# Moving k and v loads to ScalarE's queue, the residual into idle buffers, and pooled means between embedding tiles, in a two-layer mLSTM and pooling network on eight cores

**Profiler page.** One profiled execution on the slowest core, in us unless ns is written; L12 is line 12 of the kernel. 1 busy time (PEld: TensorE's weight loads), 2 busy tenths in 40 slices (PEclk: granted clock), 3 DMA queues, 4 the chain that ended last, 5 costly groups with the idle time before them and its releaser, 6 DMA issues.

```text
span 3972.3 us, 63655 instructions; the slowest of 8 cores (3881.8 to 3972.3 us)
## 1 busy us (share of the span) xinstructions
PE 3284.6 (83%) x17404; PEld 1624.2 (41%) x17724; DVE 1707.5 (43%) x3176; ACT 1275.5 (32%) x2520; POOL 882.4 (22%) x824
## 2 busy tenths in 40 slices
PE   7857753379788787979889798889999999999997
PEld 4424321234343343434334346644444444444443
DVE  3425532325244453525344254253544536355354
ACT  6224422233223223232322333232322324233242
POOL 3331212412122221223122121111221112112111
PEclk9978876689899898989978899999999999999999
DMA  7698999965766775666666557454535455353543
GB/s 234 185 230 183 179 173 209 181 193 179 169 202 165 219 195 185 174 201 195 147 219 185 175 162 218 155 190 148 178 122 202 151 173 171 132 193 123 180 160 105
DMA packets 198099, 708.93 MB, mean 178 GB/s; under 512 B 22928, under 2 KB 31504, under 8 KB 151184
## 3 DMA queue, kind: packets, MB, share of 16 engines
q1 hardware_dynamic: 196624, 702.74, 61.5%
q10 hardware_dynamic: 1152, 2.10, 0.1%
HBM read 600.22 MB, written 104.53 MB: 177 GB/s over the span
## 4 chain that ended last, share of the span: by engine, by line
PE 60%; DMA 20%; DVE 7%; issue 5%; ACT 4%; SPq 2%; POOL 2%; DVEq 0%; ACTq 0%; POOLq 0%
PE ps L658 44%; PE ps L702 9%; DMA wscr<-sb 7%; DMA hscr<-sb 5%; PE ps L660 3%; DMA sb<-xT 2%; DMA sb<-kscr 2%; DVE sb L1552 1%; DMA cscr<-sb 1%; DMA sb<-wslab 1%; DMA sb<-wscr 1%; DVE sb L1614 1%; DMA sb<-x 1%; POOL sb L1714 1%; DVE sb L1602 1%
## 5 line engine op out<-in xcount | busy, mean ns | idle before, releaser
L658 PE MATMUL ps<-sb 128*128 128x512 bf16 x9906 | 2318.2, 392 | 164.1 <-DVE sb L1564 37.9
L658 PEld LDWEIGHTS ps<-sb 128*128 128x128 bf16 x10140 | 1006.3, 100 | 1392.5 <-issue 350.2
L1576 DVE TENSOR_SCALAR sb<-ps 128x512 f32<-128x512 f32 (+1 forms) x512 | 351.7, 691 | 744.3 <-PE ps L658 690.9
L1214 ACT ACTIVATE sb<-sb 128x512 bf16<-128x512 f32 (+1 forms) x512 | 320.0, 629 | 643.6 <-DVE sb L1576 642.2
L1172 ACT ACTIVATE sb<-sb 128x512 f32<-128x512 f32 (+2 forms) x343 | 211.2, 618 | 968.9 <-DVE sb L1590 627.3
L702 PE MATMUL ps<-sb 128*128 128x512 bf16 (+2 forms) x2534 | 508.8, 352 | 9.5 <-DVE sb L1588 3.3
L1772 POOL TENSOR_TENSOR sb<-sb 128x512 f32<-128x512 f32 (+2 forms) x196 | 246.6, 1258 | 542.0 <-ACT sb L1172 539.4
L702 PEld LDWEIGHTS ps<-sb 128*128 128x128 bf16 x2608 | 227.8, 101 | 267.2 <-issue 52.5
L1714 POOL CAST sb<-sb 128x1024 bf16<-128x1024 f32 x152 | 160.7, 1057 | 764.3 <-DMA wscr<-sb 759.2
L1588 DVE TENSOR_TENSOR sb<-ps,sb 128x512 f32<-128x512 f32 (+1 forms) x128 | 88.6, 692 | 533.2 <-PE ps L658 444.9
L1769 POOL TENSOR_TENSOR sb<-sb 128x512 f32<-128x512 f32 (+2 forms) x49 | 61.4, 1253 | 832.8 <-ACT sb L1172 832.8
(11 more groups left out here) (183 smaller groups left out, 2616.9 us busy)
## 6 DMA issues: line engine op xcount, KB each, us to landing
sb<-wscr SPq DMA_DIRECT2D x364, 1024.0 KB, 5.9
sb<-wslab SPq DMA_DIRECT2D x180, 512.0 KB, 7.8
wscr<-sb SPq DMA_DIRECT2D x180, 256.0 KB, 6.9
sb<-x SPq DMA_DIRECT2D x64, 512.0 KB, 5.0
sb<-xT SPq DMA_DIRECT2D x112, 256.0 KB, 9.3
sb<-hscr SPq DMA_DIRECT2D x64, 256.0 KB, 5.8
out<-sb SPq DMA_DIRECT2D x64, 256.0 KB, 3.3
hscr<-sb SPq DMA_DIRECT2D x56, 256.0 KB, 7.0
```

The source lines that it names most:

```text
L658: return pe.matmul(PS[0:M, b, 0:T], lhsT=lhsT, rhs=rhs[:, 0:T], start=start, stop=stop)
L1214: act.activation(h1T[m][:, 0:T], rt[n % 2][:, 0:T], AF.Square).then_inc(act_sb.tick(("h1", l, b, m), ("rt", n)))
L1576: dve.tensor_scalar(wide(rt[n % 2], T), of(key), 0.0, None, ALU.max).then_inc(dve_free.tick(key))
```

**Timings so far.**

| quantity | value |
|---|---|
| time, median of 3 runs | 3965.52 us (3961.89 to 4266.53) |
| profiled execution: its own time | 3973.91 us |
| profiled execution: span of the slowest core (4) | 3972.3 us |
| spans of the eight cores | 3881.8 to 3972.3 us |
| TensorE matmuls busy | 3284.6 us, 83% |
| VectorE busy | 1707.5 us, 43% |
| ScalarE busy | 1275.5 us, 32% |
| GpSimd busy | 882.4 us, 22% |
| DMA traffic | 708.93 MB, mean 178 GB/s |

**Task.**

```python
for i in range(2):                                  # D_MODEL 1024, BATCH 4, SEQ 8192
    xn = rmsnorm(h, norm_mix[i])
    mix = mlstm_mixer(xn) if i == 0 else pool_mixer(xn)
    h = h + mix
    h = h + square(relu(rmsnorm(h, norm_mlp[i]) @ w1[i])) @ w2[i]        # D_FF 4096
    gate = sigmoid(rmsnorm(h, norm_ple[i]) @ ple_gate_w[i] + b[i])
    h = h + gate * (p[i] @ ple_w[i])                                     # PLE_DIM 256
return rmsnorm(h, norm_final)

# mlstm_mixer: u = xn @ w_in -> q, k, v, o, gates; a scan over chunks of 128 tokens, 4 heads,
# forward and backward in time (h_fwd + h_bwd); per chunk:
#   s = (q k^T) * d;  num = s v + inter * (q C);  den = sum(s) + inter * (q n)
#   C = decay * C + (w * v)^T k;  n = decay * n + w^T k
# then a norm per head, * sigmoid(o), @ w_out
# pool_mixer: u = xn @ w_in; means over windows of 2, 4, 8, 16 tokens, minus u;
#   a product per group, * scale, @ w_out
```

**Patch.**

- Loads of k, v and C of a chunk ("kv", issued by SyncE) become "kl" (k) and "vl" (v and C), issued by ScalarE. k of chunk c+2 is asked for right behind DC of chunk c; before, k of chunk c+1 went out with v and C at S of chunk c, once OB of chunk c-1 was done. Step K of the next chunk moves ahead of DC.
- The residual x of block i is loaded into buffers of the MLP's hidden layer (idle after its second product) instead of into hbuf; for block 0 into hbuf as before, but x for the mixer goes to the region of hL[0]. VectorE's sum reads it there and writes hbuf; it now waits for the store of the block before.
- Between the eight "A" products stand 2 weight jobs each instead of 4; later steps take more of them. GpSimd converts the weights of a job three steps after their load was asked for instead of two, in the same step of the plan in which SyncE stores them.
- The first three weights of the ring and the mixer's x of block 0, with its conversion, move from behind the own chunks to their start and between them; the gate steps move within the own chunks.
- The pooled means of layer 1's block b+1 stand between the embedding tiles of block b (those of block 0 in layer 0's last block) instead of all eight at the head of the block. ScalarE evicts all eight; before, VectorE evicted four of them.

```diff
@@ -138,7 +138,7 @@
         P += cast(1)
     after = {0: [("Gc", 0)], 1: [("Gt", 0)], 2: [("Gb", 0)], 3: [("Gc", 1)], 4: [("Gt", 1)], 5: [("Gb", 1)]}
     for f in range(8):
-        P += [("A", f)] + after.get(f, []) + cast(4)
+        P += [("A", f)] + after.get(f, []) + cast(2)
     P += [("Cst",)]
     ready, weighted, stored = [32] + groups[1], [], []
 
@@ -154,37 +154,39 @@
                 out += [("KW", weighted[-1])]
         return out
 
+    P += [("ring0",)] + [("xl", 0, c) for c in range(8)]
+    early = [[("xm", 0, c)] for c in range(8)]
     P += states(1)
     for j in range(2, 9):
         for idx, c in enumerate(groups[j]):
-            P += [("J2a", c, n)]
-            if j > 2 and idx < 2:
+            late = j > 2
+            P += [("J2a", c, n)] + ([("Gt", j - 1)] if late and idx == 1 else [])
+            P += [("J2b", c, n)] + X(n + 2) + [("kvst", before)]
+            if late and idx < 2:
                 P += [("Gc", j - 1)] if idx == 0 else [("Gb", j - 1)]
-            P += [("J2b", c, n)] + X(n + 2) + [("kvst", before)]
             before = c
             n += 1
-            if j > 2 and idx == 0:
-                P += [("Gt", j - 1)]
-            if j > 2 and idx == 1:
+            if late and idx == 2:
                 ready += groups[j - 1]
             P += states(2 if len(ready) + len(weighted) > 3 else 1)
             P += cast(1)
+            if j > 2 and early:
+                P += early.pop(0)
         P += [("Gs", j)]
-    P += [("kvst", before), ("mixinit",), ("ring0",)]
-    P += [("xl", 0, c) for c in range(8)] + [("xr", 0, m) for m in range(8)]
-    P += [("xm", 0, c) for c in range(8)]
-    P += [("Gc", 8)] + states(2) + [("Gt", 8)]
+    P += [("kvst", before), ("mixinit",)]
+    P += [("xr", 0, m) for m in range(8)]
+    qo0 = qo(0)
+    tail = [[("Gc", 8)], states(1) + cast(1), [("Gt", 8)] + states(1) + cast(1), [("Gb", 8)] + states(1) + cast(1)]
     ready += groups[8]
-    qo0 = qo(0)
-    tail = [[("Gb", 8)]]
     while ready or weighted:
         tail += [states(1) + cast(1)]
-    tail += [[("fwd",)]] + [[("kv", 0)], [("wm", 0)]]
+    tail += [[("fwd",), ("kl", 0), ("vl", 0), ("kl", 1)], [("wm", 0)]]
     P += spread(qo0, tail)
-    P += cast(5)
-    for g in mixer(0):
+    P += cast(8)
+    for k, g in enumerate(mixer(0)):
         P += g + cast(1)
-    P += [("xl", 1, c) for c in range(8)]
+        if k == 8:
+            P += [("xl", 1, c) for c in range(8)]
     for i in range(NBLK):
         P += l0(i, cast)
     assert state["cast"] == len(CASTS) + 3, state
@@ -210,15 +212,19 @@
         c = 4 * i + ch
         out.append([("S", c)])
         if ch + 1 < n:
-            out[-1] += [("kv", c + 1), ("wm", c + 1)]
+            out[-1] += [("vl", c + 1), ("wm", c + 1)]
         if ch > 0:
             out[-1] += [("HG", i, c - 1)]
             out.append([("HT", i, c - 1)])
         out.append([("OF", c)])
+        if ch + 1 < n:
+            out.append([("K", c + 1)])
         if c < NOWN - 1:
             out.append([("DC", c)])
-        if ch + 1 < n:
-            out.append([("K", c + 1), ("kw", c + 1)])
+            if ch + 1 < n:
+                out[-1] += [("kw", c + 1)]
+            if ch + 2 < n:
+                out[-1] += [("kl", c + 2)]
         out.append([("OB", c), ("HN", i, c)])
     c = 4 * i + n - 1
     return out + [[("HG", i, c)], [("HT", i, c)]]
@@ -263,7 +269,7 @@
     if i + 1 < NBLK:
         head = w1[:6] + [("nsum", "mlp", 0, i)] + w1[6:10]
         P += spread(head, [[("xm", i + 1, c)] for c in range(8)])
-        P += spread(qo(i + 1), [[("kv", 4 * i + 4)], [("wm", 4 * i + 4)]] + [cast(1) for _ in range(4)])
+        P += spread(qo(i + 1), [[("kl", 4 * i + 4), ("vl", 4 * i + 4), ("kl", 4 * i + 5)], [("wm", 4 * i + 4)]] + [cast(1) for _ in range(6)])
         fill = mixer(i + 1)
         mixed = [s for g in fill[-1:] for s in g]
         fill = [g + cast(1 if k % 3 == 0 else 0) for k, g in enumerate(fill[:-1])]
@@ -271,8 +277,7 @@
         P += spread(w1[10:] + w2, fill)
         if i + 2 < NBLK:
             moved[-1] = [("xl", i + 2, c) for c in range(8)]
-        for m in range(8):
-            moved.setdefault(min(m + 1, 7), []).append(("xr", i + 1, m))
+        moved[-1] = [("xr", i + 1, m) for m in range(8)] + moved.get(-1, [])
     else:
         P += spread(w1[:6] + [("nsum", "mlp", 0, i)] + w1[6:10], [])
         fuse = []
@@ -283,6 +288,7 @@
         fill = [[("p", 0, i), ("grpload",)] + [("hl", b, c) for b in range(2) for c in range(8)]]
         fill += [[("an", 0, c)] for c in range(8)] + a_tiles(0) + [[("an", 1, c)] for c in range(8)]
         P += spread(w1[10:], fill) + spread(w2, fuse + a_tiles(1))
+        moved = {m: [("mean", 0, m)] for m in range(8)}
     return P + spread(ple_tiles(0, i, mixed, moved), [])
 
 
@@ -298,7 +304,7 @@
 
 
 def l1(b):
-    P = [("mean", b, m) for m in range(8)]
+    P = []
     for m in range(8):
         if m % 4 == 0:
             P += [("slab", "po%d" % (m // 4))]
@@ -321,7 +327,8 @@
     P += spread(w2, [])
     if b + 2 <= NBLK:
         P += [s for g in a_tiles(b + 2) for s in g]
-    return P + spread(ple_tiles(1, b), [])
+    moved = {m: [("mean", b + 1, m)] for m in range(8)} if b + 1 < NBLK else {}
+    return P + spread(ple_tiles(1, b, (), moved), [])
 
 
 def build(known):
@@ -529,7 +536,7 @@
         assert xf_off <= xs_off and top[0] <= xf_end
         h1T = sbs(32, TW, BF16)
         h1_off = top[0] - 32 * 1056
-        x0 = [at_off(xf_off + 2048 * i, 512, F32) for i in range(6)]
+        xrs = [at_off(h1_off + 2112 * i, TW, F32) for i in range(8)]
         xst = [at_off(h1_off + 1056 * (20 + 2 * i), TW, F32) for i in range(6)]
         sacc = sb(TW, F32)
         ssb = at_off(tri_off, TW)
@@ -597,8 +604,11 @@
         order_X = list(range(NOWN, NCH)) + [c for g in own_groups() for c in g]
         def xs_buf(i, c):
             if i == 0:
-                return x0[c % 6]
+                return hL[0][:, c, :]
             return xs[c] if c < 2 else xst[c - 2]
+
+        def xr_buf(i, m):
+            return hbuf[:, m, :] if i == 0 else xrs[m]
 
         def xf_slot(n):
             return n % 3 if n < NOTH else n % 2
@@ -638,6 +648,7 @@
             if kind == "mlp":
                 return dve_free.at(("wout", b, c) if l == 0 else ("po", b, c))
             return dve_sb.at(("h2" if kind == "ple" else "h3", l, b, c))
+
 
 
         def pe_program(pe):
@@ -1125,6 +1136,23 @@
                 evac(("o", i, j, ch), og[ch][0:nt, j * 512:(j + 1) * 512], AF.Sigmoid,
                      src=PS[0:nt, tile_at[("o", i, j, ch)][0], :], scale=rc[0:nt, c:c + 1])
 
+            def kl(c):
+                if c < 2:
+                    act.wait_ge(*psum_full.at(("A", 7)))
+                    act.wait_ge(*pool_sb.at(("xm", 0, 7)))
+                else:
+                    act.wait_ge(*psum_full.at(("dn", c - 2)))
+                act.wait_ge(*k_out[c % 8].at(("k", c)))
+                act.dma_start(out=kb[c % 2], in_=kscr[c]).then_inc(k_in[c % 2].tick(("k", c)), 16)
+
+            def vl(c):
+                if c >= 2:
+                    act.wait_ge(*psum_full.at(("O", c - 2, 1, 1)))
+                act.wait_ge(*v_out[c % 8].at(("v", c)))
+                act.dma_start(out=vb[c % 2], in_=vscr[c]).then_inc(v_in[c % 2].tick(("v", c)), 16)
+                act.wait_ge(*c_out[c % 2].at(("c", c)))
+                act.dma_start(out=Cb[c % 2], in_=cscr[c]).then_inc(c_in[c % 2].tick(("c", c)), 16)
+
             def K(c):
                 evac(("K", c), kT[c % 2], AF.Copy, src=bank(6).bitcast(BF16)[:, 0:512])
 
@@ -1273,13 +1301,12 @@
                          scale=rcA[b % 2][0:nt, ch:ch + 1])
 
             def mean(b, m):
-                if m % 2 == 0:
-                    if b == 0:
-                        act.wait_ge(*pool_sb.at("casts"))
-                        act.wait_ge(*cast_out[m // 2 % 2].at(last_cast(m // 2 % 2)))
-                    evac(("mean", b, m), yT[m], AF.Copy)
-
-            steps = dict(X=X, J1=J1, J2a=J2a, J2b=J2b, G1s=G1s, G1n=G1w, A=A, Cst=Cst, Gs=Gs, Gb=Gb, ST=ST, fwd=fwd, q=q, o=o, K=K, OF=OF, HN=HN,
+                if b == 0:
+                    act.wait_ge(*pool_sb.at("casts"))
+                    act.wait_ge(*cast_out[m // 2 % 2].at(last_cast(m // 2 % 2)))
+                evac(("mean", b, m), yT[m], AF.Copy)
+
+            steps = dict(X=X, J1=J1, J2a=J2a, J2b=J2b, G1s=G1s, G1n=G1w, A=A, Cst=Cst, Gs=Gs, Gb=Gb, ST=ST, fwd=fwd, q=q, o=o, kl=kl, vl=vl, K=K, OF=OF, HN=HN,
                          HT=HT, wout=wout, nsum=nsum, w1=w1, w2=w2, pg=pg, pw=pw_, fuse=fuse, an=an, ncol=ncol, pi=pi, mean=mean,
                          po=po)
             for s in PLAN:
@@ -1561,7 +1588,9 @@
                 T = width(i)
                 dve.wait_ge(*psum_full.at(("wout", i, m)))
                 dve.wait_ge(*xr_in[m].at(("xr", i, m)))
-                dve.tensor_tensor(wide(hbuf[:, m, :], T), of(("wout", i, m)), wide(hbuf[:, m, :], T), ALU.add
```

(48 more changed lines are left out.)

**Predicted.** TensorE was taken to bound the kernel, busy for 3284.6 of 3972.3 us, with its idle time to be won. Layer 0's 85 us, its start's 70 and layer 1's 35 summed to 190 us, so 3775 us, range 3675 to 3880.

**Effect.** New time over old: 0.9556, so faster.

The kernel after takes 3786.81 us (median of 4 executions, 3777.45 to 4054.50) against 3963.70 us before: a ratio of 0.9556, 95% interval 0.9511 to 0.96, so about 176 us less. The experiments were measured in three sessions, in which the mean of the kernel before was 3968, 3956 and 3955 us, so a difference of some 10 us between two of them means little; where a ratio is given, it is to the kernel before.

What follows compares the result with a forecast made beforehand.

Steps and rivals of the forecast that it cites:

- the early requests for k: Layer 0: k asked for two chunks ahead from a second queue wins 80 of 111.5 us of TensorE's waits.
- the late load of the residual: Layer 0, sum behind the output product: 37.9 us of held banks put down to the late residual, 25 us won.
- the part ahead of layer 0: Around the start of layer 0: three waits of 114.0 us; 16 weight jobs, 12 MB, leave it, 70 us won.
- the means of layer 1: Layer 1: waits of the means on VectorE and idle time at block boundaries, 35 us won over eight blocks.
- the term of minus 20: Layer 0: 20 us of the gain return as gated head output waits and slower weight loads, with more weight jobs there.
- a higher clock: Less idle time may lift the granted clock, 0.61 to 0.88 in the idlest stretches, giving more; no size given.
- The feared way to a slower kernel: ScalarE blocks on stores landing, evicts late, some 3 us on each of 33 chunks: about 4060 us; over 2% slower 0.04.

**Why the prediction was right, and where its steps were not.**

The forecast was 3775 us in a range of 3675 to 3880; 3786.81 us was measured. Both the side and the size held. The sum was 190 us in four parts: the early requests for k, 80 us; the late load of the residual, 25; the part ahead of layer 0, 70, less 20 that come back in layer 0; and the means of layer 1, 35. Undoing one part of the change at a time gives 76, 49, 28 and 20 us, 173 us in all, against 176 us measured for the whole. The close fit is partly chance: the parts of 28 and 20 us are not clear of the intervals, and on the mean of the eight cores of the profiled executions the four differences are 89, 57, 40 and 43 us, 229 in all against 193. The total is near the forecast although three of the four parts missed by 15 to 24 us, as these misses are of both signs.

**The main cause is that k is asked for two chunks ahead.** The prediction took 80 us for the waits of TensorE on the load of k and on the weighted k that GpSimd makes from it. With the loads of k, v and C back in SyncE's queue and at their old places, and step K behind DC again, all else as after, the kernel took 3859 us, 76 more than the 3784 us of the kernel after, and TensorE's wait for k, 87.7 us in layer 0 before and without a row after, was 98.5 us again. The weighted k was counted in too, and its wait did not fall: on the mean of the cores 20.0 us before, 38.4 after. The requests did lower it (it is 55.4 us with them put back), but the weight jobs moved into layer 0 raised it by more.

**It is the early place, not the second queue, that gives most of it.** With the same early requests issued by SyncE the kernel took 3787 us, in one execution. Layer 0 took 1585.5 us from the first step K to the last after, 1601.6 with SyncE issuing early, 1676.9 with the late requests. Waits for k came back (51.3 us on the slowest core) and those for weight slabs went. The early requests and the new place of step K, ahead of DC, were undone together; how much each gives was not separated. The Trainium skill, "DMA: Bandwidth & Descriptors", section "Issuing engines are not separate DMA queues", says that transfers started by different engines run on the same 16 DMA engines and interleave, and that starting them on several engines only saves the time on the sequencer. The 3 us between the two kernels agree; the 16.1 us in layer 0 leave room for a small gain.

**The residual was a gain, about twice as large, but in another wait than the forecast took it from.** The prediction took 25 us of the 37.9 us that TensorE waits on core 4 for VectorE's sum behind the output product, and put that wait down to the late load of the residual x. With this part put back alone the kernel took 3833 us, 49 more. VectorE's own wait for the load is gone as forecast: 102.8 us on core 4 before; after, it waits 62.1 us there, and 93.1 us on core 0, for the store of the block before, a new wait that the diff adds and the prediction left out. But TensorE's wait for the sum did not fall: 37.9 us before and 39.3 after on core 4, 35.3 and 45.4 on the mean of the cores, and 44.9 with the part put back. What fell is its wait for the operand of the first MLP product, which VectorE makes right behind each sum: 27.1 us before, 5.0 after, 27.7 with the part put back, 23 of the 36.7 us that layer 0 then loses. The rest is open. With the old form SyncE's whole queue also stood 163.1 us behind stores, but whether that cost anything is not shown: TensorE's wait for weight slabs, which come through this queue, is 40.1 us with it and 37.5 without, on the mean of the cores.

**The step that failed is the one on the weight jobs.** The prediction gave 70 us to the early part, as 12 MB of traffic leave a stretch in which the DMA engines are over 0.9 busy, and took off only 20 for what comes back in layer 0. The early part did get shorter (own chunks 66.3 us, stretch to the first K 19.1 us), but with its whole early part undone layer 0 takes 42.8 us less, and the kernel is only 28 us slower. With the 16 jobs alone put back, the own chunks took 50.0 us more, layer 0 56.1 us less and the kernel 3776 us, no slower than after: moving the jobs gained nothing that shows. So the term of minus 20 was the one mis-sized. The jobs cost the same where they went, 32 of the 56 us as a late weighted k (on the mean of the cores 33.4 us of waits with the jobs in layer 0, 1.2 without). GpSimd's stream, in which conversion and weighted k stand one behind the other, was not looked at.

What the early part does gain would then come from the rest of it, the order in which ring, mixer x and gate steps are taken: with all of it undone the ratio to before was 0.9623 (0.9565 to 0.9681), with only the jobs undone 0.9558 (0.9465 to 0.965), a difference of some 26 us that the intervals do not settle. Which of these moves gives it was not separated, and the two kernels differ in GpSimd's conversion step as well. That step undone alone gave 0.9622 (0.9531 to 0.9713), 22 us slower than after, which may be noise too.

**The means were right in mechanism and somewhat large.** 35 us were taken; the stretch that holds them got 32.6 us shorter on the mean of the cores, with them put back alone it was 36.3 us longer and the kernel 20 us slower. Their waits are 48.8 us in that kernel, 10.7 after. ScalarE carries the four extra evictions; other products now wait 22 times for banks that it evicts, 21.3 us together.

**The clock rose as forecast, and the sum needed it.** The four terms were all idle time of TensorE, 190 us, and a higher clock was to come on top. On the mean of the cores the span fell by 192.8 us, of which 138.9 us are idle time and 53.9 us busy time (3286.0 us before, 3232.1 after, for the same matmuls). On the slowest core the granted clock rose from 0.909 to 0.931, and of the 180.4 us that its span lost 74.5 are busy time, 105.9 idle time (some 320 of 17724 matmul records are missing in either of these two traces). So less idle time was won than forecast, and the faster matmuls made up for it: in this respect the number came out partly by luck. The Trainium skill, "TensorE: Matmul & The Clock Gate", section "What's actually happening", says that the throttled clock is the default and that activity releases it. The stretches of before fit it: 0.61 where TensorE was busy for 35.31 of 100 us, 1.00 where it was busy for 99.53.

The feared way to a slower kernel, ScalarE's evictions held up by its new requests, did not show: TensorE's waits for ScalarE in layer 0 went from 9.3 to 2.3 us on core 4.

**What to carry to other kernels.**

Ask how early a load can be requested before asking from which queue: the buffer of k was free right after its last reader, and the early place was worth most of 76 us in 3960. Work moved out of a crowded stretch is a gain only if the stretch that takes it has room on every engine that the work passes, so time both stretches and the whole. When a sum of idle times comes out right, look at how much of the gain was idle time: here 139 us of 193. And a large new wait in the profile after a change does not say that the change costs: put the part back and see what it replaced.

**What was not expected of the hardware.**

A store can land late because of the loads that are issued around it. The stores of 256 KB to hscr had a median of 7.0 us from issue to landing on the page of before and 11.6 us on that of after, where 16 loads of 256 KB are issued in a row ahead of the first of them. With the residual's 8 loads taken out of that row again, each issued once the store of its tile had landed, and the other parts of the change kept, the median was 7.4 us; in the six other kernels with the row of 16 it was 10.9 to 12.6 us. Whether the row delays the stores by its place in the queue or by its bytes was not separated.

Which queue k, v and C are issued from decides which load TensorE waits for. Issued by ScalarE, k is never waited for in layer 0 and the weight slabs are, 37.5 us on the mean of the cores; with the same early requests issued by SyncE, k is waited for, 45.0 us, and the slabs not at all. Why the slabs then come in time is open.
